# Half-width sums of squares ahead of the first feed-forward stage: two products of 512 columns instead of four of 256, the second one three products later, and an earlier split of the first weight slab

## The chip, the cores and the metric

One Trainium2 chip, all 8 cores of it, with one program that has no communication between cores: each computes the outputs of its own 128 positions of the prompt (and cores 0 to 3 two samples each), and recomputes for them what it needs of the earlier ones. The metric is the device time of one execution in microseconds, that of the slowest core. The engines are called PE (TensorE), DVE (VectorE), ACT (ScalarE), POOL (GpSimd) and SP (SyncE, which issues the weight transfers).

## What is computed

One layer of a decoder in fp32. Only the first stage matters here, a half feed-forward block with an RMS norm before and behind it:

```python
def rmsnorm(x, g):
    y = xf * lax.rsqrt(jnp.mean(jnp.square(xf), axis=-1, keepdims=True) + EPS)
    return (y * g.astype(jnp.float32)).astype(x.dtype)

def half_ffn(x, pre_g, post_g, w_gate, w_up, w_down):
    h = rmsnorm(x, pre_g)
    u = jax.nn.silu(h @ w_gate) * (h @ w_up)
    return x + 0.5 * rmsnorm(u @ w_down, post_g)
```

Behind it come a combined input projection, a forgetting attention with 8 heads, a dilated attention with 12, gates and an output projection, and a second half feed-forward block. The model width is 1024, the feed-forward width 2816, the sequence 1024.

## The kernel before

**Number format.** Every fp32 matrix product is made of three products of a faster format: an operand is split into a high part (a copy into fp32r, by ACT) and a low part (the difference, by DVE), and the PE adds high·high, high·low and low·high. Activations stand with the model dimension on the 128 partitions (8 tiles of it) and the 1024 tokens as columns; a "half" is 512 columns and a "quarter" 256.

**One schedule for all engines.** `schedule()` (L135) returns a list of steps, written out by hand. Each engine's block walks through the whole list in order and issues its own part of each step, so a step's place in the list is its place in every engine's queue. A step `("ahead", step)` is issued by the PE alone, ahead of its place; the other engines do their part where the step itself stands. Semaphores order the engines between each other.

**Products and banks.** `plan()` (L309) numbers the PE's products in the PE's order and gives each the next of eight PSUM banks in turn. `pe_ready` (L630) makes a product wait until the low values of its weight slab are there and until the engine that empties the bank's previous user has done so. Of the first stage's products gate1, up1 and down1 are emptied by DVE, the row sums by ACT.

**Weight slabs.** Weights come in slabs of 128 x 1024 through a ring of three raw and three split buffers. `splits_at` (L387) sets where slab n is split into high and low values: at the first product behind the last use of slab n - 3, in the lists of both ACT (`act_split`, L607) and DVE (`dve_split`, L620), ahead of that step's own work. Slabs 0, 1 and 2 are split by the steps split_high and split_low of the start. Slabs 0, 1 belong to gate1 and up1 of tile 0, 2, 3 to those of tile 1, 4, 5 to tile 2, and so on. SP loads slab n when slab n - 3 has been split.

**The start.** x arrives in quarters, the first of them in two parts. pre_scale (L724, DVE) multiplies it by the norm's gain, pre_high (L743, ACT) and pre_low (L748, DVE) split it, and pre_square (L730, ACT) squares the raw x of a quarter into `acc`. The norm's factor 1/rms is not put into h; it multiplies the products later. pre_tree (L733, DVE) adds the eight tiles of squares of a quarter down to one in three steps, and after the fourth tree DVE also halves two gains (L1856). pre_sum (L2101, PE) multiplies that tile by a matrix of ones, so that each partition holds the column's sum, in one product for each quarter; ACT takes the root into `root` (L711) and DVE the reciprocal into `rinv_all` (L719, semaphore `recips`).

**The first feed-forward stage.** For each of 22 tiles f of the hidden width and each half, gate1 and up1 are products of 24 matmuls of 512 columns (those of f = 0 are 48 matmuls of 256 columns, `pe_first`, since x arrives in quarters). The steps gate1, gate_scale and up1 of one (f, half) make a chain: DVE reads the gate product and multiplies it by `rinv_all` (L1888, waits for `recips` of its half); ACT applies SiLU (L1661); POOL multiplies by `rinv_all` again for the up product (L1548); DVE reads the up product (L1907), ACT takes the high values (L1667) and DVE the low ones (L1910). All of it is in one order on DVE: gate_scale, u_f, u_lo of one (f, half), then gate_scale of the next.

At gate1(1, 0) POOL issues twelve DMAs of constants (L1507 to L1516), after it has seen the last pre_sum done, since one of them overwrites a buffer of x.

**The PE's order of before.** Both halves of gate1(0) and up1(0); pre_sum 0 and 1 (products 4 and 5); gate1(1,0) (product 6); pre_sum 2 and 3 (products 7 and 8, the latter in bank 0); up1(1,0) (product 9, bank 1); gate1(1,1) (bank 2); up1(1,1) (bank 3); gate1(2,0) (bank 4), and so on. Slab 4 is split at pre_sum 0, slab 5 at up1(1,1), slab 6 at gate1(2,0), slab 7 at up1(2,1).

Of the kernel before, what the change touches and what calls it, by code (L numbers as in the profile page):

```python
# [19 lines left out]
ALU, ACT, AX = mybir.AluOpType, mybir.ActivationFunctionType, mybir.AxisListType  # L20
# [3 lines left out]
D = 1024  # L24
# [10 lines left out]
HALF, QUART = NT // 2, NT // 4  # L35
# [99 lines left out]
def schedule():  # L135
    s = [("start",)]

    pre = lambda kind, q: [("pre_" + kind, q, part) for part in range(2)]
    s += [("pre_scale", 0, 0), ("pre_high", 0, 0), ("split_high", 0), ("pre_low", 0, 0), ("pre_scale", 0, 1),
          ("pre_high", 0, 1), ("split_low", 0), ("pre_low", 0, 1), ("split_high", 1), ("split_low", 1)]  # L140
    s += pre("scale", 1) + pre("high", 1) + pre("low", 1) + [("pre_square", 0)]
    s += pre("scale", 2) + pre("high", 2) + pre("low", 2) + [("pre_square", 1), ("split_high", 2), ("split_low", 2)]
    s += pre("scale", 3) + pre("high", 3) + pre("low", 3) + [("pre_square", 2), ("pre_square", 3)]
    s += [("pre_tree", q) for q in range(4)]

    last = FFN_ITERS - 1
    s += [("ahead", step) for step in (("gate1", 0, 0), ("up1", 0, 0), ("gate1", 0, 1), ("up1", 0, 1))]
    s += [("pre_sum", 0), ("pre_sum", 1), ("ahead", ("gate1", 1, 0))]
    for i in range(last):
        for f in (2 * i, 2 * i + 1):  # L150
            for half in range(2):
                s += [("gate1", f, half), ("gate_scale", f, half), ("up1", f, half)]
                s += [("pre_sum", 2), ("pre_sum", 3)] if (f, half) == (0, 0) else []
            if 4 <= f < 5 + len(BIAS_PIECES):
                s += [("bias", f - 4)]
        if i:
            s += [("down1", i - 1, m, half) for m in range(KD) for half in range(2)]
# [9 lines left out]
    ahead = lambda steps: [("ahead", step) for step in steps]  # L167
# [85 lines left out]


SCHEDULE = schedule()

VALUE_COL = {("a", n): COL_VA + 256 * n for n in range(2)}
# [8 lines left out]
def chunks_of(step):  # L266
# [24 lines left out]
    if kind == "down2":  # L291
# [6 lines left out]
                  gate1="dve", up1="dve", down1="dve", forget="dve", key="dve",  # L298
# [10 lines left out]
def plan():  # L309
    products, chunk_no, last_use, nth = {}, {}, {}, {}  # L310
    user, emptied, seen, turn = {}, dict(act=0, dve=0), {}, 0
    narrow, wide_emptied = False, None
    early = {}
    for step in SCHEDULE:
        if step[0] == "ahead":
            step = step[1]
            early[step] = None
        else:
            nth[step] = seen[step[0]] = seen.get(step[0], -1) + 1
        if step[0] == "scores" and wide_emptied is None:  # L320
            narrow, wide_emptied = True, dict(emptied)
        if step == ("merge_in", 1):
            narrow = False
        if step[0] not in EMPTIED_BY:
            continue
        who = EMPTIED_BY[step[0]]
        if step in early and early[step] is not None:
            emptied[who] += 1
            early[step].empty = emptied[who]
            continue  # L330
        names = chunks_of(step)
        for name in names:
            chunk_no.setdefault(name, len(chunk_no))
            last_use[chunk_no[name]] = len(products)
        bank = turn % (2 if narrow else 8)
        turn += 1
        if step not in early:
            emptied[who] += 1
        products[step] = Product(len(products), [chunk_no[n] for n in names], bank, who, emptied[who], user.get(bank))
        user[bank] = products[step]  # L340
        if step in early:
            early[step] = products[step]
    return products, chunk_no, last_use, nth, wide_emptied, set(early)


PRODUCTS, CHUNK_NO, LAST_USE, NTH, WIDE_EMPTIED, AHEAD_OF = plan()
# [65 lines left out]
def build(nc, A):  # L412
    ctx = ExitStack()
    with ctx:
# [27 lines left out]
        acc = t1("acc", [P, KD, NT], F32)  # L442
# [11 lines left out]
        root, rinv = t1("root", [P, 2, QUART], F32), t1("rinv", [P, 2, QUART], F32)  # L454
# [103 lines left out]
        ident, ones = pc("ident_c", [P, P], F32), pc("ones", [P, P], F32)  # L558
# [4 lines left out]
        eps_c, one_c, bf_c = pc("eps_c", [P, 1], F32), pc("one_c", [P, 1], F32), pc("b_f_c", [NHA, 1], F32)  # L563
# [6 lines left out]
        rinv_all = pc("rinv_columns", [P, NT + NB], F32)  # L570
# [21 lines left out]
        def S(name):  # L592
            if name not in sem:
                sem[name] = ctx.enter_context(nc.semaphore(name))
            return sem[name]

        w_loaded = [S(f"w_loaded{n}") for n in range(RING + MORE_RAW)]
        w_hi_done, w_lo_done, mm_done = S("w_hi_done"), S("w_lo_done"), S("mm_done")
# [28 lines left out]
        def bank_of(step, w, at=0):  # L627
            return ps[:, PRODUCTS[step].bank, at:at + w]

        def pe_ready(pe, step):  # L630

            one = PRODUCTS[step]
            if one.chunks:
                pe.wait_ge(w_lo_done, one.chunks[-1] + 1)
            if one.before is not None:
                pe.wait_ge(emptied[one.before.who], one.before.empty)

        def product(eng, step, w, at=0):

            if step[0] == "down2":  # L640
                eng.wait_ge(down2_part, DOWN_PARTS * (step[1] + 1))
            else:
                eng.wait_ge(mm_done, PRODUCTS[step].n + 1)
            return bank_of(step, w, at)
# [53 lines left out]
        squares, recips, pre_scaled, h_hi_done, h_ready = (S(n) for n in ("squares", "recips", "pre_scaled", "h_high", "h_ready"))  # L698
        pre_tree, gate_silu, gate_scaled = (S(n) for n in ("pre_tree", "gate_silu", "gate_scaled"))
# [8 lines left out]
        def quarter(q):  # L708
            return slice(q * QUART, (q + 1) * QUART)

        def act_root(act, step):  # L711
            q = step[1]
            src = product(act, step, QUART)
            if q >= 2:
                act.wait_ge(recips, q - 1)
            act.activation(root[:, q % 2, :], src, ACT.Sqrt, bias=eps_c[:, 0:1], scale=1.0 / D
                           ).then_inc(emptied["act"], 1)

        def dve_recip_pre(dve, step):  # L719
            q = step[1]  # L720
            dve.wait_ge(emptied["act"], PRODUCTS[step].empty)
            dve.reciprocal(rinv_all[:, quarter(q)], root[:, q % 2, :]).then_inc(recips, 1)

        def dve_pre_scale(dve, q, part):  # L724
            dve.wait_ge(x_in[q + part if q == 0 else q + 1], 16)
# [241 lines left out]
        def with_new(step):  # L967

            return step[1] == "b" and step[3] < 2 and step[4] == len(K_PARTS[step[3]]) - 1
# [526 lines left out]
        def _(pool):  # L1496
            for step in SCHEDULE:
# [7 lines left out]
                    pool.wait_ge(S("rb_one"), 1)  # L1505
                elif kind == "gate1" and step[1:] == (1, 0):
                    pool.dma_start(rb[0:N_BUCKETS, :], A["rel_bias"]).then_inc(sel_in, 16)  # L1507
                    pool.wait_ge(mm_done, PRODUCTS["pre_sum", 3].n + 1)
                    for dst, name in ((sel_p, "sel_prompt"), (sel_s, "sel_sample")):
                        pool.dma_start(dst[:, :, :].rearrange("p g y -> p (g y)"), A[name]).then_inc(sel_in, 16)  # L1510
                    pool.dma_start(sel_n[:, :], A["sel_new"]).then_inc(sel_in, 16)
# [12 lines left out]
                elif kind == "gate1" and step[1:] == (14, 0):  # L1524
                    for n, name in enumerate(("b1", "b2", "b3")):
                        c, keep = A["cache_" + name], (127, 256, 256)[n]
# [16 lines left out]
                elif kind == "up1" and NTH[step] < len(UPS) - 2:  # L1543
                    _, f, half = step
                    n = NTH[step]
                    pool.wait_ge(gate_silu, n + 1)
                    pool.wait_ge(recips, 2 * half + 2)
                    pool.tensor_tensor(gate_f[:, n % 2, :], gate_f[:, n % 2, :], rinv_all[:, half * HALF:(half + 1) * HALF],  # L1548
                                       ALU.mult).then_inc(gate_scaled, 1)
                elif kind == "post_row":  # L1550
# [66 lines left out]
                elif kind == "silu2":  # L1617
                    f = step[1]
# [219 lines left out]
        def _(dve):  # L1838
            for step in SCHEDULE:
# [19 lines left out]
                elif kind == "bias" and step[1] < len(BIAS_PIECES):  # L1859
                    n = step[1]  # L1860
                    w = BIAS_PIECES[n][2] - BIAS_PIECES[n][1]
                    src = product(dve, step, w)[0:3 * HPG, :]
# [3 lines left out]
                elif kind == "bias":  # L1866
                    dve.wait_ge(const_in, consts_done)
                    src = product(dve, step, 32)
# [12 lines left out]
                elif kind == "gate_scale":  # L1881
                    _, f, half = step
                    n = UPS.index(("up1", f, half))
                    src = product(dve, ("gate1", f, half), HALF)
                    dve.wait_ge(recips, 2 * half + 2)
                    if n >= 2:
                        dve.wait_ge(emptied["dve"], PRODUCTS[UPS[n - 2]].empty)
                    dve.tensor_tensor(gate_f[:, n % 2, :], src, rinv_all[:, half * HALF:(half + 1) * HALF], ALU.mult  # L1888
# [7 lines left out]
                elif kind == "up1":  # L1896
                    _, f, half = step
                    n = NTH[step]
                    src = product(dve, step, HALF)
# [12 lines left out]
                elif kind == "down1":  # L1912
                    _, i, m, half = step
                    cs = slice(half * HALF, (half + 1) * HALF)
                    src = product(dve, step, HALF)
# [11 lines left out]
                elif kind == "forget":  # L1927
                    cs = slice(step[1] * HALF, (step[1] + 1) * HALF)
                    wait_rinv(dve, cs.stop)
                    src = product(dve, step, HALF)  # L1930
# [26 lines left out]
                elif kind == "key":  # L1957
                    c0, w = key_cols(step)
                    src = product(dve, step, w + NB * with_new(step))
# [26 lines left out]
                elif kind == "value":  # L1986
                    src = product(dve, step, 256)
# [79 lines left out]
                elif kind == "low2":  # L2067
                    f = step[1]
# [7 lines left out]
        def _(pe):  # L2076
            for step in SCHEDULE:
                if step in AHEAD_OF:
                    continue
                if step[0] == "ahead":  # L2080
                    step = step[1]
# [3 lines left out]
                elif kind == "bias" and step[1] < len(BIAS_PIECES):  # L2085
# [6 lines left out]
                              stop=True).then_inc(mm_done, 1)  # L2092
                elif kind == "bias":

                    pe_ready(pe, step)
                    for g in range(3):
                        pe.matmul(bank_of(step, HPG, g * HPG), sel_s[:, g, :], rb[:, g * HPG:(g + 1) * HPG],
                                  start=True, stop=True)
                    pe.matmul(bank_of(step, 12, 16)[0:NB, :], sel_n[:, :], rb[:, :], start=True, stop=True
                              ).then_inc(mm_done, 1)  # L2100
                elif kind == "pre_sum":  # L2101
                    pe_ready(pe, step)
                    pe.wait_ge(pre_tree, 3 * (step[1] + 1))
                    pe.matmul(bank_of(step, QUART), ones[:, :], acc[:, 0, quarter(step[1])], start=True, stop=True
                              ).then_inc(mm_done, 1)
                elif kind in ("post_sum", "mix_sum"):
                    pe_row_sum(pe, step)
                elif kind in ("post_row", "mix_row"):
# [1 line left out]
                elif kind in ("gate1", "up1"):  # L2110
                    _, f, half = step
# [11 lines left out]
                elif kind == "down1":  # L2123
                    _, i, m, half = step
# [201 lines left out]
```

## Time and profile before

| | us |
|---|---|
| median of three runs | 1397.41 (1397.21 to 1416.04) |
| profiled execution, time | 1401.97 |
| profiled execution, span of the slowest core (core 2) | 1400.1 |
| spans of cores 0 to 7 | 1381.8, 1398.6, 1400.1, 1377.9, 1388.3, 1394.6, 1392.7, 1394.0 |
| PE busy on core 2 | 1298.6 (93%) |
| DVE busy on core 2 | 717.8 (51%) |
| ACT busy on core 2 | 481.0 (34%) |

The span runs from the first to the last instruction of a core in the profiled execution; that execution's own time is 1.87 us more. Unless another core is named, rows are of core 2. Of a timeline row the first number is the start from the span's start, the second the duration (of the whole group, if it is "x2" or more), then engine, line and operation; in brackets stands how long the engine was idle before it and what ended that. PEclk is the granted clock of TensorE as a share of 2.4 GHz. A matmul's duration overlaps with the next one's, so distances between starts are the time that it costs.

### The profile page before, as it was taken

The page shows a single profiled execution, that of the slowest core. Times are in us where ns is not written, and L with a number is a line of the kernel's source. Part 1 is how long each engine was busy: PE and PEld are TensorE (multiplying, and loading weights), DVE is VectorE, ACT ScalarE, POOL GpSimd, SP SyncE. Part 2 cuts the span into 40 slices and gives each one's busy share as a digit, 9 for nine tenths or more (in the row PEclk, how much of TensorE's full clock was granted, in tenths as well). Part 3 has the DMA queues.
Part 4 walks back from the last instruction along what each step waited for, and adds up shares of the span by engine and source line. Part 5 has one row for each costly group of instructions (what it writes and reads, how often), then busy time and mean ns, then how long its engine had stood idle before and what let it go on. Part 6 is the DMA issues. An engine that isn't in the chain of part 4 may idle for free. (4 is left out here: it accounts for less than half of the span.)

```text
span 1400.1 us, 17522 instructions; the slowest of 8 cores (1377.9 to 1400.1 us)
## 1 busy us (share of the span) xinstructions
PE 1298.6 (93%) x6886; PEld 1106.2 (79%) x6886; DVE 717.8 (51%) x1093; ACT 481.0 (34%) x847; POOL 219.1 (16%) x229
## 2 busy tenths in 40 slices
PE   5899999999999999999998678999997998978997
PEld 5688777777788888888886567688987786868997
DVE  6635252525243434434478755545343574567874
ACT  5321111111111121212255464433333353466773
POOL 0210100101101020100006551000003331210100
PEclk9999999999999999999999799899998785678999
DMA  7221233333212422101232332212035554455882
GB/s 211 51 60 46 52 71 64 78 57 68 64 61 55 111 68 83 61 31 60 75 91 61 121 67 79 83 48 69 22 109 173 171 153 165 136 165 190 280 270 75
DMA packets 45645, 138.42 MB, mean 99 GB/s; under 512 B 10219, under 2 KB 13965, under 8 KB 44595
## 3 DMA queue, kind: packets, MB, share of 16 engines
q1 hardware_dynamic: 31856, 113.27, 25.6%
q0 software_dynamic: 9152, 20.03, 7.2%
q10 hardware_dynamic: 4556, 3.99, 1.2%
q8 instruction: 56, 0.92, 0.3%
q14 instruction: 25, 0.20, 0.0%
HBM read 130.17 MB, written 9.75 MB: 100 GB/s over the span
## 5 line engine op out<-in xcount | busy, mean ns | idle before, releaser
L672 PE MATMUL ps<-h,w_hi 128*128 128x512 f32 (+2 forms) x832 | 328.6, 395 | 11.4 <-DVE w_lo L624 9.7
L624 DVE TENSOR_TENSOR w_lo<-w_raw,w_hi 128x1024 fp32r<-128x1024 f32 (+1 forms) x209 | 267.8, 1288 | 124.6 <-ACT w_hi L618 122.9
L673 PE MATMUL ps<-h,w_hi 128*128 128x512 f32 (+2 forms) x832 | 326.5, 392 | 0.0
L674 PE MATMUL ps<-h,w_lo 128*128 128x512 f32 (+2 forms) x832 | 324.5, 390 | 0.0
L618 ACT ACTIVATE w_hi<-w_raw 128x1024 fp32r<-128x1024 f32 (+1 forms) x209 | 215.6, 1041 | 195.5 <-PE ps L674 157.6
L672 PEld LDWEIGHTS ps<-h,w_hi 128*128 128x128 f32 x832 | 158.3, 190 | 49.8 <-DVE w_lo L624 10.6
L674 PEld LDWEIGHTS ps<-h,w_lo 128*128 128x128 f32 x832 | 158.2, 190 | 34.4
L673 PEld LDWEIGHTS ps<-h,w_hi 128*128 128x128 f32 x832 | 158.3, 190 | 33.4
L672 PE MATMUL ps<-u_hi,w_hi 128*128 128x512 f32 x352 | 138.3, 393 | 6.2 <-issue 3.3
L673 PE MATMUL ps<-u_lo,w_hi 128*128 128x512 f32 x352 | 137.5, 391 | 0.0
L674 PE MATMUL ps<-u_hi,w_lo 128*128 128x512 f32 x352 | 137.5, 391 | 0.0
L1919 DVE TENSOR_TENSOR acc<-acc,ps 128x512 f32<-128x512 f32 x160 | 105.6, 682 | 49.4 <-PE ps L674 48.6
L1548 POOL TENSOR_TENSOR gate_f<-gate_f,rinv_columns 128x512 f32<-128x512 f32 x42 | 54.4, 1296 | 487.1 <-ACT gate_f L1661 487.0
L1907 DVE TENSOR_TENSOR u_f<-ps,gate_f 128x512 f32<-128x512 f32 x44 | 30.4, 690 | 153.3 <-PE ps L674 95.8
L1667 ACT ACTIVATE u_hi<-u_f 128x512 fp32r<-128x512 f32 x44 | 27.8, 632 | 209.9 <-DVE u_f L1907 209.9
L1661 ACT ACTIVATE gate_f<-gate_f 128x512 f32<-128x512 f32 x44 | 27.8, 632 | 182.4 <-DVE gate_f L1888 182.4
L682 PE MATMUL ps<-h_own,w_hi 128*128 128x260 f32 x352 | 84.8, 343 | 4.3 <-DVE h_own L2061 4.3
L672 PEld LDWEIGHTS ps<-u_hi,w_hi 128*128 128x128 f32 x352 | 66.3, 188 | 23.7 <-issue 5.1
L2153 PE MATMUL ps<-w_hi,h 128*128 128x256 f32 (+1 forms) x264 | 78.4, 297 | 2.0 <-DVE w_lo L624 2.0
L684 PE MATMUL ps<-h_own,w_lo 128*128 128x130 f32 x352 | 79.8, 227 | 0.0
L1888 DVE TENSOR_TENSOR gate_f<-ps,rinv_columns 128x512 f32<-128x512 f32 x44 | 30.4, 690 | 94.0 <-PE ps L674 93.8
L674 PEld LDWEIGHTS ps<-u_hi,w_lo 128*128 128x128 f32 x352 | 66.4, 189 | 14.1
(332 smaller groups left out, 2095.8 us busy)
## 6 DMA issues: line engine op xcount, KB each, us to landing
w_raw<-w_chunks SPq DMA_DIRECT2D x201, 512.0 KB, 4.2
x_quarter<-x_t POOLq DMA_DIRECT2D x4, 1024.0 KB, 9.1
x_quarter<-x_t SPq DMA_DIRECT2D x3, 1024.0 KB, 16.4
bias_rows<-bias_row POOLq DMA_DIRECT2D x3, 1024.0 KB, 45.1
w_raw<-w_chunks SPq DMA_DIRECT2D x8, 384.0 KB, 4.6
bias<-bias_rows POOLq DMA_DIRECT2D x8, 256.0 KB
cache_rows<-cache_b ACTq DMA_DIRECT2D x4, 384.0 KB, 3.9
bias<-bias_rows POOLq DMA_DIRECT2D x8, 160.0 KB
```

What stands on the lines that cost most here:

```text
L618: act.activation(hi_of[at][:, 0:w], raw_of[raw][:, 0:w], ACT.Copy).then_inc(w_hi_done, 1)
L624: dve.tensor_tensor(lo_of[at][:, 0:w], raw_of[raw][:, 0:w], hi_of[at][:, 0:w].bitcast(F32), ALU.subtract).then_inc(w_lo_done, 1)
L672: pe.matmul(out, hi[:, n, :], r_hi, start=(n == 0), stop=False)
L673: pe.matmul(out, hi[:, n, :], r_lo, start=False, stop=False)
L674: last = pe.matmul(out, lo[:, n, :], r_hi, start=False, stop=(n == tiles - 1))
L682: pe.matmul(bank_of(step, 2 * NO).rearrange("p (a c) -> p a c", a=2), hi[:, n, :], both, start=(first and n == 0), stop=False)
L684: last = pe.matmul(bank_of(step, NO), lo[:, n, :], both[:, 0, :], start=False, stop=(end and n == tiles - 1))
L1548: pool.tensor_tensor(gate_f[:, n % 2, :], gate_f[:, n % 2, :], rinv_all[:, half * HALF:(half + 1) * HALF], ALU.mult).then_inc(gate_scaled, 1)
L1888: dve.tensor_tensor(gate_f[:, n % 2, :], src, rinv_all[:, half * HALF:(half + 1) * HALF], ALU.mult).then_inc(emptied["dve"], 1)
L1907: dve.tensor_tensor(u_f[:, n % 2, :], src, gate_f[:, n % 2, :], ALU.mult).then_inc(emptied["dve"], 1)
L1919: dve.tensor_tensor(acc[:, m, cs], acc[:, m, cs], src, ALU.add).then_inc(emptied["dve"], 1)
L2153: pe.matmul(out, h[:, k, 0, cs], hi_of[slot][:, at], start=(k == 0), stop=False)
```

## The change

Three parts. (1) In the start, the low values of slab 0 (split_low 0) are made ahead of the scaling, high and low part of the second half of quarter 0. (2) pre_sum 0 and 1 are products of 512 columns, each for a half; root and reciprocal are of 512 columns too. (3) pre_sum 0 comes before gate1(1,0) as before; up1(1,0) and gate1(1,1) are issued ahead as well, and pre_sum 1 comes behind them. In the lists of ACT and DVE, pre_tree 2 stands right ahead of pre_sum 0, and pre_tree 3 (with the halving of the gains) and pre_sum 1 behind up1(0,0). Waits that counted quarters count halves.

```diff
-    s += [("pre_scale", 0, 0), ("pre_high", 0, 0), ("split_high", 0), ("pre_low", 0, 0), ("pre_scale", 0, 1),
-          ("pre_high", 0, 1), ("split_low", 0), ("pre_low", 0, 1), ("split_high", 1), ("split_low", 1)]
+    s += [("pre_scale", 0, 0), ("pre_high", 0, 0), ("split_high", 0), ("pre_low", 0, 0), ("split_low", 0),
+          ("pre_scale", 0, 1), ("pre_high", 0, 1), ("pre_low", 0, 1), ("split_high", 1), ("split_low", 1)]
...
-    s += [("pre_tree", q) for q in range(4)]
+    s += [("pre_tree", 0), ("pre_tree", 1)]
...
     s += [("ahead", step) for step in (("gate1", 0, 0), ("up1", 0, 0), ("gate1", 0, 1), ("up1", 0, 1))]
-    s += [("pre_sum", 0), ("pre_sum", 1), ("ahead", ("gate1", 1, 0))]
+    s += [("pre_tree", 2), ("pre_sum", 0)]
+    s += [("ahead", step) for step in (("gate1", 1, 0), ("up1", 1, 0), ("gate1", 1, 1))]
...
-                s += [("pre_sum", 2), ("pre_sum", 3)] if (f, half) == (0, 0) else []
+                s += [("pre_tree", 3), ("pre_sum", 1)] if (f, half) == (0, 0) else []
...
         def act_root(act, step):
-            q = step[1]
-            src = product(act, step, QUART)
-            if q >= 2:
-                act.wait_ge(recips, q - 1)
-            act.activation(root[:, q % 2, :], src, ACT.Sqrt, bias=eps_c[:, 0:1], scale=1.0 / D
+            src = product(act, step, HALF)
+            if step[1]:
+                act.wait_ge(recips, 1)
+            act.activation(root[:, :, :].rearrange("p a c -> p (a c)"), src, ACT.Sqrt, bias=eps_c[:, 0:1], scale=1.0 / D
...
         def dve_recip_pre(dve, step):
-            q = step[1]
+            half = step[1]
             dve.wait_ge(emptied["act"], PRODUCTS[step].empty)
-            dve.reciprocal(rinv_all[:, quarter(q)], root[:, q % 2, :]).then_inc(recips, 1)
+            dve.reciprocal(rinv_all[:, half * HALF:(half + 1) * HALF], root[:, :, :].rearrange("p a c -> p (a c)")
+                           ).then_inc(recips, 1)
...
-                    pool.wait_ge(mm_done, PRODUCTS["pre_sum", 3].n + 1)
+                    pool.wait_ge(mm_done, PRODUCTS["pre_sum", 1].n + 1)
...
-                    pool.wait_ge(recips, 2 * half + 2)
+                    pool.wait_ge(recips, half + 1)
...
-                    dve.wait_ge(recips, 2 * half + 2)
+                    dve.wait_ge(recips, half + 1)
...
-                    pe.wait_ge(pre_tree, 3 * (step[1] + 1))
-                    pe.matmul(bank_of(step, QUART), ones[:, :], acc[:, 0, quarter(step[1])], start=True, stop=True
-                              ).then_inc(mm_done, 1)
+                    pe.wait_ge(pre_tree, 6 * (step[1] + 1))
+                    pe.matmul(bank_of(step, HALF), ones[:, :], acc[:, 0, step[1] * HALF:(step[1] + 1) * HALF], start=True,
+                              stop=True).then_inc(mm_done, 1)
```

## Rows read from the trace of the kernel before

**Rows 1.** The page: its head and the granted clock in 40 equal slices.
```profile
span 1400.1 us, 17522 instructions; the slowest of 8 cores (1377.9 to 1400.1 us)
...
PEclk9999999999999999999999799899998785678999
```

**Rows 2.** Timeline of the PE, 38 to 71 us.
```profile
38.41 1.03 PE L2104 MATMUL ps<-acc,ones 128*128 128x256 f32 x4
39.09 0.59 PE L672 MATMUL ps<-h,w_hi 128*128 128x512 f32 x1
...
44.85 0.59 PE L2104 MATMUL ps<-acc,ones 128*128 128x256 f32 x2
49.42 1.22 PE L2104 MATMUL ps<-acc,ones 128*128 128x256 f32 x2 [3.97 <-DVE gate_f L1888]
52.37 0.77 PE L672 MATMUL ps<-h,w_hi 128*128 128x512 f32 x1 [1.73 <-DVE u_f L1907]
...
59.43 0.39 PE L672 MATMUL ps<-h,w_hi 128*128 128x512 f32 x1
...
70.53 0.39 PE L672 MATMUL ps<-h,w_hi 128*128 128x512 f32 x1
```

**Rows 3.** Stretch of 2.7 us: its length, busy time, granted clock, DMA.
```profile
52.40:55.10 2.70, 2.70 (x7) 2.13 (x8) 1.09 (x2) 2.65 (x5) 0.00 (x0) 0.50 0.00 0
```

**Rows 4.** Timeline of VectorE, 12 to 57 us.
```profile
12.90 1.22 DVE L624 TENSOR_TENSOR w_lo<-w_raw,w_hi 128x1024 fp32r<-128x1024 f32 x1
...
37.67 0.43 DVE L741 TENSOR_TENSOR acc<-acc 128x256 f32<-128x256 f32 x1
...
40.34 1.94 DVE L738 TENSOR_TENSOR acc<-acc 128x1024 f32<-128x1024 f32 x2
...
45.21 3.36 DVE L722 RECIPROCAL rinv_columns<-root 128x256 f32<-128x256 f32 x2
...
54.70 3.37 DVE L722 RECIPROCAL rinv_columns<-root 128x256 f32<-128x256 f32 x2 [1.10 <-ACT root L716]
```

**Rows 5.** Timeline of ScalarE, 38 to 56 us.
```profile
38.67 1.06 ACT L618 ACTIVATE w_hi<-w_raw 128x1024 fp32r<-128x1024 f32 x1 [1.74 <-PE ps L661]
...
52.90 1.28 ACT L716 ACT_TABLE_LOAD   x1
54.20 0.84 ACT L716 ACTIVATE root<-ps,eps_c 128x256 f32<-128x256 f32 x2
```

**Rows 6.** Timeline of VectorE, 58 to 92 us.
```profile
58.17 0.69 DVE L1888 TENSOR_TENSOR gate_f<-ps,rinv_columns 128x512 f32<-128x512 f32 x1
60.99 0.69 DVE L1907 TENSOR_TENSOR u_f<-ps,gate_f 128x512 f32<-128x512 f32 x1 [2.13 <-POOL gate_f L1548]
...
62.99 0.68 DVE L1888 TENSOR_TENSOR gate_f<-ps,rinv_columns 128x512 f32<-128x512 f32 x1
68.88 0.69 DVE L1907 TENSOR_TENSOR u_f<-ps,gate_f 128x512 f32<-128x512 f32 x1 [5.20 <-issue]
...
74.60 0.68 DVE L1907 TENSOR_TENSOR u_f<-ps,gate_f 128x512 f32<-128x512 f32 x1
...
78.07 0.68 DVE L1888 TENSOR_TENSOR gate_f<-ps,rinv_columns 128x512 f32<-128x512 f32 x1
...
87.39 0.69 DVE L1888 TENSOR_TENSOR gate_f<-ps,rinv_columns 128x512 f32<-128x512 f32 x1 [3.47 <-PE ps L674]
89.73 1.47 DVE L624 TENSOR_TENSOR w_lo<-w_raw,w_hi 128x1024 fp32r<-128x1024 f32 x1 [1.65 <-ACT w_hi L618]
```

**Rows 7.** Timeline of the PE at 755 us: core 2, then core 0.
```profile
755.22 0.77 PE L672 MATMUL ps<-u_hi,w_hi 128*128 128x512 f32 x1 [2.77 <-issue]
...
754.90 0.47 PE L672 MATMUL ps<-u_hi,w_hi 128*128 128x512 f32 x1 [2.77 <-issue]
```

**Rows 8.** One stretch on core 0, then core 2: length, busy (x), granted clock.
```profile
1100.00:1200.00 100.00, 87.80 (x526) 77.14 (x526) 66.88 (x145) 48.18 (x105) 29.37 (x32) 0.80 0.55 168
...
1100.00:1200.00 100.00, 91.46 (x492) 78.13 (x491) 59.90 (x135) 43.84 (x95) 29.23 (x31) 0.70 0.45 143
```

## The prediction

> **What bounds the kernel now.** I read the page first [rows 1]: eight cores end between 1377.9 and 1400.1 us, and the granted clock of TensorE is near full until about 750 us and lower in the last third. Then the timeline of the PE from 38 us on [rows 2], because the change ends there. The reader is to see one break in a long run of matmuls: the two first row sums start at 38.41, the product gate1(1,0) at 39.09, the next instruction is issued at 44.85, and then the engine waits, 3.97 us for `gate_f` (L1888) at 49.42 and 1.73 us for `u_f` (L1907) at 52.37. These are waits for PSUM banks: row sum 3 is product 8 of the round robin and takes bank 0, which gate1(0,0) holds until VectorE has read it, and up1(1,0) takes bank 1 from up1(0,0). After the wait the engine runs seven matmuls in 2.7 us at a granted clock of 0.50, which is 1.2 GHz [rows 3]; it had been idle for most of the seven microseconds before. From 59.43 to 70.53 two products take 11.10 us, so one takes 5.55 at the full clock; the first after a row sum took 5.76 (39.09 to 44.85). gate1(2,0) starts at 70.53. From there to 750 us the core is bound by the PE, so an earlier start of gate1(2,0) moves what follows.
>
> Why the bank is late is in VectorE's timeline [rows 4]: all four trees of squares stand ahead of the first reciprocal; tree 3 starts at 40.34, and the two reciprocals at 45.21, whose results gate_scale(0,0) needs.
>
> **The change, part by part.** On the PE the order becomes: row sum 0 (512 columns), gate1(1,0), up1(1,0), gate1(1,1), row sum 1, up1(1,1), gate1(2,0). That the three products can run without a wait: their banks are 5, 6 and 7, which nobody has used, and weight slab 3, which up1(1,0) reads, is split by VectorE right behind tree 1 (38.10 and 1.2 us), long before 44.6. Row sum 1 takes bank 0 and up1(1,1) bank 1, over 11 us later than now; gate_scale(0,0) comes some 2.5 us earlier, since tree 3 and two small gain operations (40.34 to about 42.9) are now behind it. Both old waits go, 5.70 us, with them the half clock (seven matmuls at 0.43 instead of 0.23, 1.4 us) and the slow pace of sums 2 and 3.
>
> What is late next is bank 2. gate1(2,0) takes it from gate1(0,1), which VectorE can read only with the reciprocals of the second half, and these hang on row sum 1, now three products later. There is one more thing in that chain. A weight slab is split where the last product of the slab three before has been issued. Slab 5 (up1 of tile 2) waits for gate1(1,1), and the next product is now row sum 1: its split lands in ScalarE's program ahead of the root and in VectorE's ahead of the reciprocal. Before it stood at up1(1,1). So I add up from the end of gate1(1,1):
>
> Row sum 0 has as many columns as the two sums of before, 0.68 us (38.41 to 39.09). gate1(1,0) starts at 39.09 less the 0.2 of the next paragraph, 38.89; three products of 5.76, 5.55 and 5.55 end at 55.75. Another engine sees the end of a 512-column product 0.2 us after the next one can start (gate_scale(2,1) at 87.39 [rows 6], the next product at 70.53 + 3 × 5.55 = 87.18): 55.97. ScalarE's split takes 1.06 [rows 5], and the load begins behind it: 57.04. The table load for the root follows, 1.30 with the step to the root [rows 5]: 58.34. It is there before too; now it is on the path. The root of 512 columns is not in the trace: two of 256 take 0.84, one about 0.47 of it; between 0.47 and 0.94 for 512 I take 0.70: 59.04. VectorE: one reciprocal of 512; two of 256 and the step to gate_scale take 3.47 (54.70 to 58.17) [rows 4, 6]; for one of 512 the bounds are 3.3 and 3.5, I keep 3.47: 62.55. Its own split of slab 5 (1.2 us) is hidden beside the table load. gate_scale 0.69 and the release 0.06: gate1(2,0) starts at 63.30. The PE itself would be there at 55.75 + 0.68 + 5.76 = 62.19, so a wait of 1.1 us is left. 70.53 − 63.30 = 7.2 us gained.
>
> ScalarE's table load can stand elsewhere: if it is issued while ScalarE waits for the product, the chain is 1.3 us shorter, the PE's 62.19 decides, and the gain is 8.3. In the trace the root follows its load after 1.30 us, with a load of 1.28 [rows 5]. The Trainium skill (ScalarE: Activation LUTs, "What ACT_TABLE_LOAD costs") counts about 1.38 us of drain on top of the load at each switch. By that rule the wait would be an estimated 2.5 us and the gain 5.8; the row shows no such drain.
>
> **The moved split of slab 0.** Its low values (12.90) go ahead of the four scalings of the second half of quarter 0, so the first product can start about 1.5 us earlier. It then meets the second half of quarter 0 about 0.5 us later than now, and all later quarters hang on x arriving and on VectorE. The end of it is bounded by row sum 0, which waits for tree 1: that ends at 38.10 [rows 4] where the sum now starts at 38.41. At most 0.3 is gained; if the broken start holds the PE at half clock longer, up to 0.6 is lost. I take 0.2 gained.
>
> **GpSimd and the backlog.** GpSimd's twelve DMA issues at gate1(1,0) stand in its queue between its multiply of (0,1) and that of (1,0), and both come later now. I follow VectorE behind the new wait with the steps of before [rows 6]: gate_scale(0,1) at 62.55 instead of 58.17; u_f(1,0) 10.71 later, with the DMA issues in it (58.17 to 68.88): 73.26; the next u_f after 2.82 + 2.00 (58.17 to 60.99 to 62.99): 78.08; then the split of slab 6 and gate_scale(2,0), 3.47 (74.60 to 78.07): 81.55; u_f and gate_scale(2,1): 86.37; and slab 7's low values end 3.6 after it (87.39 to 89.73, and 1.2): 89.97. up1(3,0) needs them at 63.30 + 5 × 5.55 = 91.05. The cover is 1.1 us; were it gone, each microsecond of lateness would cost one. Slab 5 itself is early now, and the loads of SyncE follow the splits and come earlier or the same. The constants that GpSimd loads are first read by the bias pieces, tens of microseconds later.
>
> With two products fewer every bank number moves by two, and each bank is still eight products back; in the attention stage, where two banks alternate, the parity stays. I cost this at nothing.
>
> Sum: the profiled execution took 1401.97 us around a span of 1400.1; less 7.2, 1394.8. It stands 4.6 above the median of 1397.41; carried over, the forecast is 1390.2 us.
>
> **Rivals.**
> First, the clock falls in the new wait of 1.1 us. For it: it fell in the present break, and at 755 us one core with a wait of 2.77 us resumed at half clock (a matmul of 0.77) where another, with the same wait, resumed at full clock (0.47) [rows 7]. Against: the new wait is shorter. Price: up to 2.7 us at half clock as in rows 3, so 1.4 us: gain 5.8, 1391.6.
> Second, the load is hidden, or the early start pays 0.1 more: gain 8.3, 1389.1.
> Third, the table change behind a split takes longer than the step of 1.30 in rows 5, which followed a shorter copy: at twice that step the gain is 5.9, 1391.5. Against it is that the load itself takes 1.28 there. The drain that the Trainium skill counts, cited above, would act in this way.
> Fourth, the other side: the clock of the last third. The same instructions at 1100 to 1200 us were granted 0.70 on core 2 and 0.80 on core 0 [rows 8], and the spans of cores differ by up to 22 us [rows 1]. Where an engine with small products comes 7 us earlier to the points at which the clock rises or falls, the slowest core may lose more than it gained: from 7.2 us of added time, some 14 us more of that stage at half clock, the result is slower. At 10 us it would be 1400.2. Against: the time is a maximum over eight cores, which one core's luck hardly moves, in either direction.
> Fifth, the change only moves the wait: if slab 7 or the bank chain grew by over 5 us beyond my sum, the gain would be under 2: 1395.5 or more. I find no row of such size.
>
> **How the numbers follow.** The forecast (a gain of 6.2 to 8.0) has 0.62; the clock in the new wait 0.12; the load hidden 0.08; the longer table change 0.03; the late clock on the wrong side 0.08; only a moved wait 0.04; the rest, 0.03, is a larger gain by luck of the late clock. The range is 1384 to 1396.5: below by the bound of 8.3 and some 5 us of late clock, above to a gain of 1. Two per cent of this time, about what a measurement of this kernel can tell from no change, is 28 us; all cases but a bad late clock are far inside: faster 0.01, same 0.97, slower 0.02.
>
> **What would show it.** Right: in the PE's timeline no gap at 45 to 52 us, three products in a row from about 39 to 55.8, then row sum 1, up1(1,1), and one gap of about 1.1 us before gate1(2,0) near 63.3, released by `gate_f` L1888; in ScalarE's the order split, load, root. Wrong: a load ahead of the split; a granted clock of 0.5 behind 63 us; a gap released by `w_lo` near 91 us; or gate1(2,0) at 63 and a span that is not 6 to 8 us shorter, which would put the loss behind 750 us.

## The result, and the profile after

The changed kernel takes 1394.55 us (median of 21 runs), the kernel before 1399.9 (median of 21). The ratio is 0.995 with a 95% interval of 0.9932 to 0.9968, which is 7.0 us less (4.5 to 9.5); it compares only executions in which no die ran in the slower state of lower clock, while the medians, 5.35 apart, take in all. The forecast was 7.2 less, and 1390.2 us: the time lies in the stated range and 4.35 above that figure, 2.5 of it because the forecast started from a median of three runs (1397.41). By the yardstick of two per cent the two kernels are the same. The profiled execution took 1392.34 us around a span of 1390.5 (core 6); the spans of cores 0 to 7 were 1380.6, 1380.8, 1376.3, 1379.3, 1376.6, 1387.8, 1390.5 and 1390.2.

The page after, its head and its clock slices, to be held against rows 1:

```profile
span 1390.5 us, 17507 instructions; the slowest of 8 cores (1376.3 to 1390.5 us)
...
PEclk9999999999999999999999889899998795679998
```

The slices look alike; a gain of 7 us can't be read there. The span is 9.6 us shorter than the 1400.1 of before, but each is that of one slowest core in one execution. The gain is to be read in the timeline of the PE. Core 6, the slowest of this execution, from row sum 0 on (the lines that answer to rows 2; code lines of the changed kernel from 137 on are one higher than before outside the sums):

```profile
36.72 1.02 PE L2105 MATMUL ps<-acc,ones 128*128 128x512 f32 x2
37.17 0.79 PE L673 MATMUL ps<-h,w_hi 128*128 128x512 f32 x1
...
54.22 1.02 PE L2105 MATMUL ps<-acc,ones 128*128 128x512 f32 x2
54.67 0.80 PE L673 MATMUL ps<-h,w_hi 128*128 128x512 f32 x1
...
61.87 0.47 PE L673 MATMUL ps<-h,w_hi 128*128 128x512 f32 x1 [1.07 <-DVE gate_f L1889]
```

No bracket stands between 37.17 and 61.87: three products run through in 17.05 us, row sum 1 comes at 54.22, and the two waits of rows 2 (3.97 and 1.73 us) are gone. One new wait of 1.07 us stands ahead of gate1(2,0), for `gate_f` as forecast. The matmul behind it shows 0.47, not 0.77: the full clock (granted 1.00 from 61.90 to 64.60). It is so on all eight cores.

What the wait hangs on is in ScalarE's and VectorE's timelines of the same core:

```profile
54.48 1.06 ACT L619 ACTIVATE w_hi<-w_raw 128x1024 fp32r<-128x1024 f32 x1 [5.78 <-PE ps L675]
55.55 1.28 ACT L716 ACT_TABLE_LOAD   x1
56.85 0.69 ACT L716 ACTIVATE root<-ps,eps_c 128x512 f32<-128x512 f32 x1
```

```profile
55.64 1.23 DVE L625 TENSOR_TENSOR w_lo<-w_raw,w_hi 128x1024 fp32r<-128x1024 f32 x1 [3.74 <-ACT w_hi L619]
57.57 3.35 DVE L722 RECIPROCAL rinv_columns<-root 128x512 f32<-128x512 f32 x1 [0.71 <-ACT root L716]
61.03 0.69 DVE L1889 TENSOR_TENSOR gate_f<-ps,rinv_columns 128x512 f32<-128x512 f32 x1
```

The order is split, load, root, reciprocal, gate: the chain of the prediction, row by row. From 54.22 (where row sum 1 starts) to 61.87 it takes 7.65 us; the prediction's sum for the same steps was 7.55 (55.75 to 63.30).

To compare kernels I use three marks on each of the eight cores, since x arrives up to 2 us earlier or later from one execution to the next: the end of tree 1 on VectorE, the start of gate1(2,0), and the PE's wait of 2.7 to 2.8 us near 750 us, behind which the first stage's norm begins. Medians over the eight cores of one profiled execution each, in us; the last column is explained below:

| kernel | tree 1 to gate1(2,0) | gate1(1,0) to gate1(2,0) | tree 1 to the mark near 750 | the same, less stray waits |
|---|---|---|---|---|
| before | 33.5 | 31.5 | 717.6 | 717.1 |
| after | 25.3 | 24.7 | 710.2 | 709.4 |
| start_alone | 33.0 | 32.3 | 716.8 | 716.6 |
| halves_in_place | 24.75 | 23.5 | 716.7 | 716.7 |
| quarters_one_later | 34.2 | 32.6 | 717.7 | 717.7 |
| split5_behind | 24.1 | 23.5 | 708.5 | 707.9 |
| load_early | 24.5 | 23.9 | 709.0 | 708.4 |
| recip_twice | 28.5 | 27.9 | 715.3 | 714.8 |
| pool_longer | 25.3 | 24.7 | 710.3 | 709.5 |
| halves_split5 | 24.1 | 23.5 | 708.2 | 707.9 |

Between gate1(2,0) and 750 us the prediction took the core to be bound by the PE. That is nearly so, but from 319 to 375 us the PE of some cores waits for the low values of a weight slab: 0 to 3.56 us in all on a core before, 0 to 1.33 after (core 1: 1.16 at 322.34). I can tie these waits to none of the edits. The last column has them subtracted core by core; differences below some 0.3 us there should not be read.

Before to after it is 7.4 us at the last mark, and 7.7 without the stray waits. Behind it the cores took 624 to 645 us before and 628 to 644 us after, so the last third differs from core to core as before, and shows neither a loss nor a gain that these traces can resolve.

### The profile page after: what moved, and what is told of

It reads as the page before. It is cut to its first block and busy times, and to the rows that moved or that the text cites. A ratio compares the mean times of both kernels' runs of the same rounds, so it can differ in the third digit from the quotient of the medians.

```text
span 1390.5 us, 17507 instructions; the slowest of 8 cores (1376.3 to 1390.5 us)
## 1 busy us (share of the span) xinstructions
PE 1290.4 (93%) x6882; PEld 1097.2 (79%) x6882; DVE 716.6 (52%) x1091; ACT 479.6 (34%) x845; POOL 219.4 (16%) x229
## 5 line engine op out<-in xcount | busy, mean ns | idle before, releaser
L674 PEld LDWEIGHTS ps<-u_lo,w_hi 128*128 128x128 f32 x352 | 66.4, 189 | 13.6
```

The lines of the kernel that those rows point to most:

```text
L674: pe.matmul(out, hi[:, n, :], r_lo, start=False, stop=False)
```

## Experiments

**start_alone**: the first part by itself, on the kernel before.

```diff
-          ... ("pre_low", 0, 0), ("pre_scale", 0, 1), ("pre_high", 0, 1), ("split_low", 0), ("pre_low", 0, 1),
+          ... ("pre_low", 0, 0), ("split_low", 0), ("pre_scale", 0, 1), ("pre_high", 0, 1), ("pre_low", 0, 1),
```

> The kernel before with only the low values of slab 0 moved ahead of the other half of quarter 0. My theory: TensorE starts more than 1 us earlier against VectorE's work, meets one gap of some 0.5 us at the second half of quarter 0, and the first row sum then stands within 0.3 us of the end of tree 1 on every core; on the cores of before that were already there (core 2: 38.10 and 38.41) nothing is gained, on those that were late (row sum at 38.6 to 39.4) up to 1 us. The wait chain behind is untouched: 3 to 4 us for gate_f L1888, about 2 us for u_f, and from gate1(1,0) to gate1(2,0) 31 to 33 us, so the start of gate1(2,0), which hangs on VectorE, moves by less than 0.5 us. Rival: the early start is worth its whole 1 us or more at gate1(2,0).

Row sum 0 stood 0.04 us behind the end of tree 1 in the median and at most 0.12; before it was 0.46, and up to 1.74 on the cores whose clock rose late. The gap at the second half of quarter 0 was 0.46 us on every core, and seven cores had a second one at 30.6 to 32.6 us, of 0.23 to 0.61, which I had not expected: the PE had caught up with VectorE there too. gate1(2,0) came 0.5 us earlier against tree 1, at the edge of what I had allowed, the mark near 750 us 0.8 (0.5 without the stray waits). The wait for `gate_f` became longer, to 4.17 to 4.30 us on all cores, where I had written 3 to 4 and before had 2.54 to 4.27: the earlier PE mostly waits longer for the same VectorE. The theory holds in the main; by itself, this part is worth half a microsecond.

**halves_in_place**: the width alone, sum 1 at its old place, the old start. The lines are against the changed kernel, whose own lines for these steps go.

```diff
+    s += [("pre_tree", q) for q in range(4)]
...
+    s += [("pre_sum", 0), ("ahead", ("gate1", 1, 0))]
...
+                s += [("pre_sum", 1)] if (f, half) == (0, 0) else []
```

> The kernel before with row sums, roots and reciprocals of 512 columns at the old places (sum 1 right behind gate1(1,0), all four trees ahead, slab 0's split as before). Two bank turns are freed by the width alone: sum 1 takes bank 6, up1(1,0) bank 7, gate1(1,1) bank 0. My theory, new since the trace after: both old waits go by the width alone and no wait for gate_f appears before gate1(2,0), which starts 23.6 us after gate1(1,0) (after: 24.7); but slab 5 is then split only at up1(1,1), about 75 us in VectorE's list, and up1(2,0) waits for its low values some 6 to 7 us near 68 us, so the gain is only 1 to 2 us at the mark near 750 us. Rival: the place three products later is what takes the waits away; then the wait for gate_f near 49 us stays at 3 us or more.

As the theory had it: both waits near 50 us went, gate1(2,0) started 23.5 us after gate1(1,0), 1.2 earlier than in the changed kernel, and then nearly all of it was lost at once. The PE of core 2, around up1(2,0):

```profile
73.84 0.79 PE L672 MATMUL ps<-h,w_hi 128*128 128x512 f32 x1 [6.69 <-DVE w_lo L624]
74.43 0.63 PE L673 MATMUL ps<-h,w_hi 128*128 128x512 f32 x1
```

The wait for slab 5 was 5.46 to 7.00 us, and the matmuls behind it run at half clock (0.63 each). VectorE's timeline shows why: it splits slab 5 only at up1(1,1), behind the u_f that had to wait for GpSimd, whose multiply stands behind its twelve DMA issues. The bracket at 68.02 names a matmul; GpSimd's own multiply, the last row here, ends at 67.93 and came later:

```profile
68.02 0.69 DVE L1907 TENSOR_TENSOR u_f<-ps,gate_f 128x512 f32<-128x512 f32 x1 [5.17 <-PE ps L674]
...
72.34 1.45 DVE L624 TENSOR_TENSOR w_lo<-w_raw,w_hi 128x1024 fp32r<-128x1024 f32 x1 [1.64 <-ACT w_hi L618]
...
66.58 1.35 POOL L1548 TENSOR_TENSOR gate_f<-gate_f,rinv_columns 128x512 f32<-128x512 f32 x1
```

At the last mark the width alone gained 0.9 us of 7.4 (0.4 of 7.7 without the stray waits). So the place of sum 1, three products later, takes no wait for a bank away; it gives slab 5 an earlier place, since gate1(1,1) is the last product of slab 2, and the next product is then the step at which both engines split slab 5.

**quarters_one_later**: the place without the width, as far as it can be had.

```diff
-    s += [("pre_sum", 0), ("pre_sum", 1), ("ahead", ("gate1", 1, 0))]
+    s += [("pre_sum", 0), ("pre_sum", 1)]
+    s += [("ahead", step) for step in (("gate1", 1, 0), ("up1", 1, 0))]
```

> The kernel before with four sums of 256 columns, up1(1,0) issued ahead of sums 2 and 3 (later than that they cannot come: sum 3 would take bank 2, which is freed only by its own result). My theory: the place alone gives nothing. Sums 2 and 3 take banks 0 and 1, gate1(1,1) takes bank 2, which waits for gate_scale(0,1) near 58 us. gate1(2,0) starts 31 to 33 us after gate1(1,0), as before. Rival (the place is what counts): 27 us or less.

gate1(2,0) came 32.6 us after gate1(1,0), no earlier than before. The PE waited 0.5 to 1.6 us for `u_f` and then 6.04 us on every core for `gate_f`, ahead of gate1(1,1) in bank 2. Four sums, with gate1(1,1) ahead of them too, would be a circle: sum 3 would take bank 2, which is emptied only with sum 3's own result. That follows from the numbering and was not run.

**split5_behind**: the changed kernel with slab 5's split at the step up1(0,1), behind root and reciprocal.

```diff
-        at.setdefault(steps[place], []).append(n)
+        at.setdefault(steps[place] if n != 5 else ("up1", 0, 1), []).append(n)
```

> The changed kernel with the split of slab 5 moved from ahead of root and reciprocal of sum 1 to the step up1(0,1), behind gate_scale(0,1). My theory: the split stood on the path for its 1.06 us; the wait of 1.07 us ahead of gate1(2,0) shrinks to 0.1 us or less, that is 23.6 to 23.75 us from gate1(1,0) to gate1(2,0) instead of 24.7, and up1(2,0) doesn't wait for slab 5. Rival: the chain is set by the reciprocal and the table load alone (the split ran beside them), and the wait stays at 1.0 us.

No wait is left between 33 and 110 us on any core, 23.5 us from gate1(1,0) to gate1(2,0). The number is the one expected, but the edit moves more than the split. Core 6:

```profile
49.29 1.28 ACT L716 ACT_TABLE_LOAD   x1
55.79 0.69 ACT L716 ACTIVATE root<-ps,eps_c 128x512 f32<-128x512 f32 x1 [5.22 <-PE ps L2105]
...
56.58 3.35 DVE L722 RECIPROCAL rinv_columns<-root 128x512 f32<-128x512 f32 x1 [4.11 <-ACT root L716]
```

With no split queued ahead of it, the table load runs at 49.29, as soon as ScalarE is free, instead of behind the split. So the split had held the load on the path too: 1.06 and 1.30 us, 2.36 together. The chain gets shorter by less, because the root now waits for row sum 1 itself. That sum starts at 54.73, the reciprocal 1.85 us later, where in the changed kernel it starts 3.35 later (54.22 to 57.57): 1.50 less. Of these the PE can use 1.24: gate1(2,0) comes 6.41 us behind row sum 1 instead of 7.65. The run shows that the split and what hangs on it were on the path; it doesn't show the 1.06 by itself.

**load_early**: the changed kernel with a one-element root ahead of the split.

```diff
+                if step == ("pre_sum", 1):
+                    act.activation(small[:, 0, 0:1], eps_c[:, 0:1], ACT.Sqrt)
                 if step in SPLITS:
                     act_split(act, SPLITS[step])
```

> The changed kernel with a one-element root on ScalarE ahead of the split of slab 5, so that the table load for the root is issued while ScalarE still waits for gate1(1,1). My theory: the load stood on the path with its 1.28 us and without a drain; the chain gets 1.3 us shorter, the wait of 1.07 us ahead of gate1(2,0) goes, 23.5 us from gate1(1,0) to gate1(2,0) as in split5_behind. The row of the root then starts about 0.05 us behind the split's end. Rival (a change of table costs a further 1.4 us somewhere): the root starts more than 1 us behind the split even so, and a wait of some size stays.

I was wrong here. The wait was to go, with a chain 1.3 us shorter; it shrank from 1.07 to 0.27 us, and gate1(2,0) came 0.8 earlier. On ScalarE the load was indeed gone from between split and root (core 6):

```profile
54.62 1.06 ACT L619 ACTIVATE w_hi<-w_raw 128x1024 fp32r<-128x1024 f32 x1 [4.21 <-PE ps L675]
55.59 0.67 ACT L716 ACTIVATE root<-ps,eps_c 128x512 f32<-128x512 f32 x1
```

But VectorE wasn't ready: its own split of slab 5 runs beside the load, and with the load gone it became the last step ahead of the reciprocal.

```profile
55.79 1.23 DVE L625 TENSOR_TENSOR w_lo<-w_raw,w_hi 128x1024 fp32r<-128x1024 f32 x1 [3.69 <-ACT w_hi L619]
56.93 3.35 DVE L722 RECIPROCAL rinv_columns<-root 128x512 f32<-128x512 f32 x1
```

The reciprocal starts 1.14 us after the start of VectorE's split, where in the changed kernel it starts 1.93 after it. The prediction's rival "the load is hidden" (a gain of 8.3, with the PE's own 62.19 deciding) left this out; it would have given about 8.0. No drain behind the load shows: in the changed kernel the root starts 1.30 us after the load's start, with a load of 1.28. That answers the prediction's estimate of a wait of 2.5 us, which counted such a drain; the wait is 1.07.

**recip_twice**: a second reciprocal ahead of that of sum 1.

```diff
+            if half:
+                dve.reciprocal(diag[:, 0:2, :, :].rearrange("p n a c -> p (n a c)"), root[:, :, :].rearrange("p a c -> p (a c)"))
             dve.reciprocal(rinv_all[:, half * HALF:(half + 1) * HALF], ...
```

> The changed kernel with one more reciprocal of 512 columns into a scratch tile ahead of that of sum 1. My theory of the chain: the wait ahead of gate1(2,0) grows by the full 3.35 us to 4.4 us. With it the price of the clock: in the kernel before a wait of some 4 us was followed by 7 to 14 matmuls at half clock (1.2 GHz); if that comes back on most cores, gate1(1,0) to gate1(2,0) is 28.1 us and the stretch behind it loses a further 1.4 to 2.8 us against the changed kernel. Rival: the wait of 1.07 us had slack elsewhere and grows by less than 3 us; or the clock holds and nothing is lost behind.

The wait grew to 4.27 to 4.29 us, by 3.2 of the 3.35 that one reciprocal takes (two in a row overlap a little). The clock came down on all eight cores. Core 0, behind the wait:

```profile
65.03 0.77 PE L673 MATMUL ps<-h,w_hi 128*128 128x512 f32 x1 [4.27 <-DVE gate_f L1891]
65.60 0.63 PE L674 MATMUL ps<-h,w_hi 128*128 128x512 f32 x1
66.02 0.63 PE L675 MATMUL ps<-h,w_lo 128*128 128x512 f32 x1
```

Starts are 0.43 us apart there (granted clock 0.50 from 66 to 68 us), for 8 to 14 matmuls, and 0.23 behind. From gate1(2,0) to the last mark it took 686.8 us, 1.9 more than after. Against the runs without a wait (23.5 us from gate1(1,0) to gate1(2,0)), a wait of 4.3 us in brackets costs 4.4 and then 1.9, one of 1.07 costs 1.2.

**pool_longer**: one more multiplication on GpSimd behind its DMA issues.

```diff
+                    if n == 2:
+                        pool.tensor_tensor(diag[:, 0:2, :, :].rearrange("p n a c -> p (n a c)"), gate_f[:, n % 2, :], rinv_all[:, half * HALF:(half + 1) * HALF],
+                                           ALU.mult)
```

> The changed kernel with one more multiplication of 512 columns on GpSimd (1.3 us, into a scratch tile) ahead of that of (1,0), right behind its twelve DMA issues. In the changed kernel slab 7's low values end 1.0 us ahead of the product up1(3,0) (core 6: 88.66 against 89.6). My theory of the cover: TensorE now waits 0.2 to 0.5 us for w_lo before up1(3,0), near 90 us, and nowhere before; the rest is hidden. Rival (the cover is larger, VectorE catches up before): no wait at all; or the wait is the full 1.3 us.

The gap is there, on every core, at up1(3,0) and nowhere else. Core 0:

```profile
91.28 0.40 PE L675 MATMUL ps<-h,w_lo 128*128 128x512 f32 x1
91.76 0.50 PE L673 MATMUL ps<-h,w_hi 128*128 128x512 f32 x1
```

The two starts are 0.48 us apart instead of 0.23, and slab 7's low values there were made from 90.24 on, for 1.47 us. The profile prints no bracket there; the gap is seen in the distance of the starts. Of 1.3 us of lateness 1.0 was cover.

**halves_split5**: wide sums with sum 1 at its old place, all trees ahead, the new start, slab 5 split at up1(0,1).

> halves_in_place with the new start of slab 0 and with the split of slab 5 moved to the step up1(0,1): the sums are 512 wide and stand at their old places, all trees ahead. Theory (width frees the banks, the place of sum 1 matters only through where slab 5 is split): no wait for gate_f or u_f, no wait for w_lo near 68 us, 23.5 us from gate1(1,0) to gate1(2,0), the mark near 750 us 1.2 us earlier than the changed kernel's, as in split5_behind. Rival (trees 2 and 3 behind the first gate are part of the gain): gate_scale(0,1) comes too late or slab 5 does, and a wait of over 0.5 us appears between 60 and 92 us.

As expected: the marks are those of split5_behind, with no wait from 33 to 110 us. Where sum 1 and trees 2 and 3 stand makes no difference once slab 5 is placed by itself.

**The three timed together**, on one chip, five rounds each:

> The changed kernel itself, beside the next two on one chip. The marks in the trace say 7 to 8 us less than before up to 750 us and nothing different behind; the ratio to the kernel before should be 0.994 to 0.995, with an interval of some 0.003 either way, since the slowest of eight cores varies by several microseconds with the clock of the last third.

> The changed kernel with the split of slab 5 behind the root and the reciprocal. By the marks 1.2 us less than the changed kernel at every core; the ratio to the kernel before should be 0.993 to 0.994. A difference of 1 us from the changed kernel is less than this timing resolves; a rival by which the tighter packing costs clock in the last third would show as a ratio of 0.996 or more.

> Wide sums at their old places, the new start and slab 5's split at up1(0,1). By the marks the same as split5_timed: 0.993 to 0.994 of the kernel before. Rival: packing costs clock later, 0.996 or more.

| kernel | ratio to before (95%) | mean of all eight cores' spans |
|---|---|---|
| before | 1 | 1390.2 |
| after | 0.9954 (0.9931 to 0.9977) | 1384.0 |
| split5_timed | 0.9946 (0.9924 to 0.9968) | 1381.8 |
| halves_split5_timed | 0.9940 (0.9916 to 0.9965) | 1381.9 |

The order of the ratios is that of the marks; the intervals overlap, so by the time of the slowest core none of the three can be told from another, and by the yardstick of two per cent all are the same as before. After and split5_timed stand a little above the ranges that were expected. The rival by which packing costs clock, 0.996 or more for the two variants, isn't seen in their ratios, but the intervals don't exclude it. The mean over the eight cores, which the slowest one's luck moves less, is 2.2 and 2.1 us below after; from the scatter of the executions that difference is uncertain by about 1.1 (one standard error), so it points the way of the marks and is no proof.

## Why the prediction was right, point by point

**The break goes.** Right, though not by the part of the change that the prediction credited (see the place of sum 1, below): both waits and the half clock behind them are gone on all eight cores.

**The chain behind the third product.** Each term, predicted and measured on core 6: product end seen 0.22 and 0.26; split 1.07 and 1.07; load and step 1.30 and 1.30; root 0.70 and 0.69, and the reciprocal starts 0.03 behind it; reciprocal and step 3.47 and 3.46; gate and release 0.75 and 0.84. The wait was predicted at 1.1; the bracket says 1.07, the distance of starts against split5_behind 1.24. split5_behind shows that split and load together were on the path, load_early that 0.8 us of the load was, and recip_twice that the reciprocal was. What the prediction didn't see is that the split is also what keeps the load on the path.

**Row sums.** Row sum 0 takes 0.45 us up to the next product, not 0.68, but the three products behind it take 17.05 instead of 16.86, so the sum is nearly the same (17.50 and 17.54).

**The size.** I worked on core 2, which was the slowest, and its break was the shortest after the wait (seven slow matmuls, where other cores had up to 14). Tree 1 to gate1(2,0) fell from 32.4 to 25.3 us there, 7.1, and by 8.2 in the median of cores. At the mark near 750 us 7.4 was left; 0.3 of the difference are stray waits, the other 0.5 stays unexplained. The time of the slowest core fell by 7.0 (4.5 to 9.5), which can't tell 7.2 from 8.2: that it met the forecast so closely is in part luck.

**The start.** 0.2 us assumed. start_alone shows 0.5 in the median. In the wide order row sum 0 sets the pace up to gate1(2,0), so the start counts there in full: tree 1 to gate1(2,0) is 24.1 to 25.7 us in halves_in_place, with the old start, and 24.1 on seven cores of halves_split5, with the new one (24.8 on the eighth), 0.7 in the median. The bound of 0.3 was read from core 2. Before, cores 4 and 5 had their row sum right behind tree 1 and nothing to gain, cores 0, 3 and 7 stood 1.5 to 1.7 us behind it. The term was sized too small for these. The loss that the prediction allowed for, a clock that rises later, did not show: it rose at 14.8 to 17.9 us, before at 15.3 to 19.9.

**What the place of sum 1 does.** Here the reasoning stopped short, although the sum was right. I put the end of both waits down to the new order of products as a whole, and read the early split of slab 5 only as a cost. halves_in_place shows the two apart: the width frees the banks and by itself removes both waits; the place three products later is what brings slab 5's split forward, and without it up1(2,0) waits 5.5 to 7.0 us. Of the 7.4 us, the width alone brings 0.9. The place alone, as far as quarters_one_later has it, brings nothing. The early split of slab 5 cost 1.24 us at gate1(2,0) and spared that wait of 5.5 to 7.0. The prediction also counted on tree 3 moving behind the first gate (2.5 us earlier there); halves_split5, with all trees ahead, loses nothing by it.

**The backlog.** Right: the cover ahead of up1(3,0), predicted at 1.1 us, was about 1.0, and pool_longer used it up.

**The rivals.** The clock didn't fall in the wait of 1.07 us; it does with one of 4.3 (recip_twice). The table change took no longer behind a split (1.30 us). The last third showed no shift beyond its spread. That the wait would only move was wrong for after and true of halves_in_place.

## What to carry to other kernels

A change in the number of products moves two things at once where banks and weight buffers go round in turn: which bank each product waits for, and at which step each weight slab is prepared. Work out both before crediting a gain to one. Where a slab's preparation is placed by a rule, look at what it is queued ahead of: one such split stood in front of the step that everybody waited for and was still the better place, and putting it by hand right behind that step took the rest of the wait. Ask also what an item in a queue holds back besides itself: here the table load, which ran ahead of its root's wait as soon as the split was gone. And for a gain well below the spread of the slowest core, compare marks on every core against a common earlier event; here they told kernels apart that timing couldn't, once the waits that had nothing to do with the change were taken out.

## What the runs showed of the hardware

A wait of 1.07 us left the clock at 2.4 GHz on all eight cores of every run that had it; one of 4.3 us was followed by 8 to 14 matmuls at 1.2 GHz on all eight, and cost 1.9 us beyond itself. The wait of 2.7 to 2.8 us near 750 us, over the eight cores of the ten kernels of the table, was followed by a first matmul of 0.47 us, the full clock, in 56 cases of 80, by one of 0.76 or 0.77, the half clock, in 16, and by one between in 8. A table load of ScalarE ran before the wait of its activation had ended (49.29 and 55.79 us in split5_behind), and the activation came 1.30 us after the load's start where nothing else held it. At the start of the kernel the clock rose at very different times though the PE ran the same matmuls, 13 to 27 of them at half clock first: from 14.8 us on one core to 17.9 on another in the changed kernel and from 15.3 to 19.9 before. A root of 512 columns from PSUM took 0.68 us against 0.47 for one of 256; one reciprocal of 512 took 3.35 us, as long as two of 256 (3.36).
